# Four of 31 depthwise taps, and the eviction, moved from TensorE and ScalarE to VectorE

**Profile.** One profiled execution on the slowest core, in us unless ns is written; L12 is line 12 of the kernel. 1 busy time (PEld: TensorE's weight loads), 2 busy tenths in 40 slices (PEclk: granted clock), 3 DMA queues, 4 the chain that ended last, 5 costly groups with the idle time before them and its releaser, 6 DMA issues.

```text
span 2757.2 us, 40030 instructions; the slowest of 8 cores (2743.3 to 2757.2 us)
## 1 busy us (share of the span) xinstructions
PE 2477.9 (90%) x13592; PEld 1237.1 (45%) x13592; DVE 1148.4 (42%) x1796; ACT 1385.5 (50%) x1922; POOL 178.0 (6%) x253
## 2 busy tenths in 40 slices
PE   3799998899999999747769999999997999999995
PEld 1265554455555555423333333333333555555552
DVE  2521253554202520173655557666547452024204
ACT  2721364554113621354659999899955551133112
POOL 1000000011000000302320000000000000000000
PEclk9899999999999999968889999999998999999998
DMA  9254104499534652543100000000132564346532
GB/s 198 79 130 69 21 12 85 134 160 200 102 54 94 134 118 49 82 132 84 39 20 1 1 1 1 1 1 1 31 84 103 128 153 90 55 94 152 97 58 107
DMA packets 60322, 217.48 MB, mean 79 GB/s; under 512 B 6112, under 2 KB 26944, under 8 KB 55008
## 3 DMA queue, kind: packets, MB, share of 16 engines
q0 software_dynamic: 28496, 109.56, 24.3%
q1 hardware_dynamic: 31632, 105.37, 11.8%
HBM read 277.69 MB, written 43.06 MB: 116 GB/s over the span
## 4 chain that ended last, share of the span: by engine, by line
PE 77%; DVE 9%; DMA 5%; issue 4%; ACT 3%; POOL 1%; SPq 0%; DVEq 0%; ACTq 0%; POOLq 0%
PE psum L623 27%; PE psum L644 13%; PE psum L901 10%; PE psum L919 9%; PE psum L689 5%; PE psum L597 3%; PE psum L729 3%; DVE ntmp L1303 2%; PE psum L540 2%; DVE xblk L1306 2%; PE psum L674 2%; DMA awb<-ada_w 1%; DVE ntmp L1635 1%; DVE ntmp L1333 1%; PE psum L739 1%
## 5 line engine op out<-in xcount | busy, mean ns | idle before, releaser
L623 PE MATMUL psum<-HB,wgu 128*128 128x512 bf16 (+1 forms) x4224 | 768.9, 343 | 0.0
L1277 ACT ACTIVATE pT<-psum 128x1024 bf16<-128x1024 f32 (+1 forms) x608 | 560.1, 999 | 32.1 <-PE psum L901 27.2
L623 PEld LDWEIGHTS psum<-HB,wgu 128*128 128x128 bf16 x4224 | 411.3, 98 | 346.9
L1391 DVE TENSOR_TENSOR actb<-psum,tmpf 128x512 bf16<-128x512 f32 (+1 forms) x264 | 158.5, 601 | 669.1 <-PE psum L623 591.8
L1064 ACT ACTIVATE tmpf<-psum 128x512 f32<-128x512 f32 (+1 forms) x264 | 138.0, 523 | 412.8 <-PE psum L623 412.4
L1635 DVE RECIPROCAL ntmp<-psum 64x512 f32<-64x512 f32 x80 | 268.4, 3355 | 158.2 <-PE psum L919 157.4
L644 PE MATMUL psum<-actb,wdb 128*128 128x512 bf16 (+1 forms) x1716 | 310.2, 344 | 0.0
L644 PEld LDWEIGHTS psum<-actb,wdb 128*128 128x128 bf16 x1716 | 167.9, 98 | 141.2
L1073 ACT ACTIVATE HB<-psum 128x512 bf16<-128x512 f32 (+1 forms) x96 | 50.4, 525 | 320.9 <-PE psum L644 320.9
L1303 DVE SCALAR_TENSOR_TENSOR ntmp<-HB,Gcoef,nrs 128x512 f32<-128x512 bf16 (+1 forms) x168 | 111.8, 666 | 231.4 <-ACT nrs L986 203.0
L901 PE MATMUL psum<-HB,KM 96*128 96x512 bf16 (+1 forms) x608 | 176.9, 371 | 5.7 <-issue 4.2
(11 more groups left out here) (209 smaller groups left out, 2424.4 us busy)
## 6 DMA issues: line engine op xcount, KB each, us to landing
wgu<-wgu POOLq DMA_DIRECT2D x88, 512.0 KB, 7.0
x_scr<-xblk SPq DMA_DIRECT2D x12, 2048.0 KB, 9.5
xblk<-x_scr SPq DMA_DIRECT2D x12, 2048.0 KB, 11.7
wdb<-wdn POOLq DMA_DIRECT2D x26, 704.0 KB, 7.7
xblk<-x SPq DMA_DIRECT2D x8, 2048.0 KB, 10.2
awb<-ada_w POOLq DMA_DIRECT2D x24, 512.0 KB, 13.3
awbx<-ada_w POOLq DMA_DIRECT2D x24, 512.0 KB, 13.4
x_scr<-xblk SPq DMA_DIRECT2D x6, 1024.0 KB, 10.8
```

The costliest lines, as they stand in the source:

```text
L623: i = pe.matmul(ps[b][:, :n], wgu[s][:, kc, half * 128:(half + 1) * 128], HB[gi][:, kc, lt:lt + n], start=(kc == 0), stop=(kc == 7))
L1277: act.activation(pT[u % 4][:, :, :n], psum[:, b:b + 2, :n], AF.Exp, scale=0.125 if HEADS[j][0] == "g" else 96.0 ** -0.5).then_inc(*pe_x.in ...
L1391: dve.tensor_tensor(actb[:, hc, lt:lt + n], ps[bk.of[("u", l, hc, gt)]][:, :n], tmpf[t_i % 4][:, :n], ALU.mult).then_inc(*hid.inc((l, hc, ...
```

**Starting point.**

| what | us |
|---|---|
| median of 3 runs | 2757.05 |
| the runs | 2756.38 to 3133.92 |
| profiled execution, its time | 2758.72 |
| profiled execution, span of its slowest core | 2757.2 |
| TensorE matmuls busy | 2477.9 (90%) |
| VectorE busy | 1148.4 (42%) |
| ScalarE busy | 1385.5 (50%) |
| window 163 to 305 us (31-tap convolution): TensorE busy | 142.0 of 142.0 |
| the same window: VectorE busy | 17.1 |
| the same window: ScalarE busy | 15.1 |

**Computes.**

```python
CF_WIDTH = D_MODEL // 2     # 512 channels
CF_KERNEL = 31

def _depthwise_conv(x, w):
    width = w.shape[0]
    pad = (width - 1) // 2
    return lax.conv_general_dilated(x, w[:, None, :].astype(x.dtype), window_strides=(1,),
                                    padding=[(pad, width - 1 - pad)],
                                    dimension_numbers=("NWC", "WIO", "NWC"),
                                    feature_group_count=x.shape[-1])

def _conv_mixers(h, w_in, sc_w, cf_b_in, cf_dw_w, cf_dw_b, cf_ln_g, cf_ln_b, w_out, b_out):
    u = h @ w_in
    ...
    z = ub[..., :CF_WIDTH] * jax.nn.sigmoid(ub[..., CF_WIDTH:])
    z = _depthwise_conv(z, cf_dw_w) + cf_dw_b
    z = jax.nn.silu(_layernorm(z, cf_ln_g, cf_ln_b))
    return jnp.concatenate([ya, z], axis=-1) @ w_out + b_out
```

**Change tried.** TensorE sums 27 of the 31 taps. For the other four VectorE multiplies a window of `zpad` by the tap's column of weights, adds three more in the same way into a float32 buffer, and takes the finished sum out of PSUM together with bias and buffer, one block behind its own taps. Only 27 tap matrices are made for a group. ScalarE's evictions are gone; before the next stage writes `tmpf`, ScalarE waits for VectorE's last eviction.

```diff
+PE_TAPS = 27
@@ TensorE
-                for j in range(31):
+                for j in range(PE_TAPS):
                     i = pe.matmul(ps[b][:, :n], (dg, dgo)[ci % 2][:, j, :], zpad[ci][:, p0 + j:p0 + j + n],
-                                  start=(j == 0), stop=(j == 30))
+                                  start=(j == 0), stop=(j == PE_TAPS - 1))
                 i.then_inc(*dwm.inc((ci, bi)))
                 side.tick()
@@ ScalarE
         for ci in range(4):
             for bi, (gt, grp, lt, n, v) in enumerate(CONV_BLOCKS):
-                act.wait_ge(*dwm.at((ci, bi)))
-                act.activation(cat0[:, 4 + ci, gt:gt + n], ps[bk.of[("dw", ci, bi)]][:, :n], AF.Identity, bias=cv("dwb", ci), scale=1.0
-                               ).then_inc(*dwv.inc((ci, bi)))
                 side.tick()
...
+        act.wait_ge(*dwv.at((3, last)))
@@ VectorE
         def taps(ci):
-            for j in range(31):
+            for j in range(PE_TAPS):
                 dve.tensor_scalar((dg, dgo)[ci % 2][:, j, :], ident_b[:], cv("dww", j * 4 + ci), None, ALU.mult
...
+        def evict31(ci, bi):
+            (gt, grp, lt, n, v) = CONV_BLOCKS[bi]
+            dve.wait_ge(*dwm.at((ci, bi)))
+            dve.wait_ge(*dwa.at((ci, bi, 30)))
+            dve.scalar_tensor_tensor(cat0[:, 4 + ci, gt:gt + n], ps[bk.of[("dw", ci, bi)]][:, :n], cv("dwb", ci),
+                                     tmpf[bi % 2][:, :n], ALU.add, ALU.add).then_inc(*dwv.inc((ci, bi)))
         for ci in range(4):
             for bi in range(last + 1):
+                (gt, grp, lt, n, v) = CONV_BLOCKS[bi]
+                t = tmpf[bi % 2][:, :n]
+                if bi >= 2 or ci:
+                    dve.wait_ge(*dwv.at((ci, bi - 2) if bi >= 2 else (ci - 1, last - 1 + bi)))
+                for j in range(PE_TAPS, 31):
+                    z = zpad[ci][:, PADS31[bi] - 15 + j:PADS31[bi] - 15 + j + n]
+                    if j == PE_TAPS:
+                        dve.wait_ge(*zg.at((ci, last)))
+                        dve.tensor_scalar(t, z, cv("dww", j * 4 + ci), None, ALU.mult).then_inc(*dwa.inc((ci, bi, j)))
+                    else:
+                        dve.wait_ge(*dwa.at((ci, bi, j - 1)))
+                        dve.scalar_tensor_tensor(t, z, cv("dww", j * 4 + ci), t, ALU.mult, ALU.add).then_inc(*dwa.inc((ci, bi, j)))
+                if bi:
+                    evict31(ci, bi - 1)
                 side.tick()
+            evict31(ci, last)
             if ci < 3:
                 dve.wait_ge(*dwm.at((ci, last)))
```

More of the change, by code:

```diff
@@ L410, in build_pass @@
     dwv = sig("conv31_evacuated")
+    dwa = sig("conv31_own_taps")
     lnm = sig("ln_summed")
```

**After the run.** New time over old: 0.9943, so faster.

| what | before | after |
|---|---|---|
| median, us | 2756.72 | 2741.08 |
| profiled execution, time | 2758.72 | 2740.16 |
| profiled execution, spans of the eight cores, mean | 2750.4 | 2735.3 |
| TensorE matmuls in the 31-tap stage | 744 | 648 |

The ratio is 0.9943, 95% interval 0.9920 to 0.9965, that is 10 to 22 us less; the medians differ by 15.6 us.

What follows compares the result with a forecast made beforehand. The prediction took TensorE's matmul count to bound the 31-tap stage, with VectorE's added work hidden beside it: 2757.05 - 17.4 = 2739.6 us. It predicted 2740 us, 8 times in 10 between 2734 and 2747 us.

Steps and rivals of the forecast that it cites:

- the stage is paced by the number of matmuls: 31-tap convolution: TensorE alone sets the pace at full clock; 4 of 31 matmuls fewer per block saves 17.4 us.
- VectorE's added work would lie beside TensorE's: 31-tap stage: per 128-channel group VectorE needs about 26 us, against TensorE's 29.4 us without riders, 31.7 us with six.
- The size of that work: 31-tap stage: five VectorE passes per block, about 3.8 us wide and 2.4 us narrow, plus 0.23 us for a rider.
- ScalarE's evictions were off the path and free nothing: 31-tap stage: taking the evictions from ScalarE was claimed to save no time.
- one late eviction at the stage's end would not be waited for: End of 31-tap stage: one narrow VectorE eviction, while TensorE has 6.9 us of projections that wait for neither eviction.
- VectorE could become the limit if its cost for a block doubled: 31-tap stage: passes of about 1.5 us make VectorE pace wide blocks at 7.8 us, ending near 2775 us; no separate chance.
- the sets made inside the 31-tap stage: 31-tap stage: VectorE's tap matrices, counted per group at 27/31 of 5.1 us within its about 26 us.
- the whole gain would reach the end: After the 31-tap stage: nothing later depends on absolute time, so all 17.4 us should come off the kernel's time.

**Why the prediction was right.**

The main cause of the gain is that TensorE, which fills the 31-tap stage without a gap, has 96 of its 744 convolution matmuls less: the stage fell from 140.9 to 123.5 us on every core, by 17.4 us. With all 31 taps put back on TensorE and only the evictions left on VectorE, the stage was 140.9 us again and the time that of the kernel before, ratio 0.9999 (0.9988 to 1.0010).

- That the stage is paced by the number of matmuls, and that 4/31 of its blocks' 134.9 us, 17.4 us, would come off: right to the tenth. The kernel's median fell by 15.6 us, from 2756.72 to 2741.08 us, 0.57%; 2740 us had been predicted.
- That VectorE's added work would lie beside TensorE's: right. VectorE's busy time in the stage rose from 16.9 to 86.4 us of 123.7, and with its four taps left out of the sum, 57 us less of its work, the stage was the same 123.5 us.
- The size of that work was put a little high. About 26 us to a group of 128 channels were forecast; it was 19 to 24 us. Five passes had been priced at 752 ns for a wide block (512 columns); four of them took 747 to 751 ns, but the first tap, a pass with only one tensor operand, took 488 ns. A wide block's cycle on VectorE came to 3.9 us, against TensorE's 5.86 us and the 0.38 us of the small modulation matmuls slipped in behind it (a rider).
- That ScalarE's evictions were off the path and free nothing: right. In the run with all 31 taps on TensorE and the evictions on VectorE, ScalarE had 0.47 us of work left in the stage and no stretch was shorter.
- That one late eviction at the stage's end would not be waited for: right. The projections behind follow at once, and their stretch stayed at 125.5 us.
- That VectorE could become the limit if its cost for a block doubled, the way to a slower kernel: it did not happen here, but the mechanism is real. With eight taps on VectorE and 23 on TensorE a wide block took 7.3 us on VectorE against 5.0 us on TensorE, and the kernel 2781.0 us in its one execution, 17.6 us above the kernel before on the same chip. What held TensorE up there were PSUM banks that VectorE freed late.
- One term was missing. In the gated-unit stage in front, VectorE makes two sets of tap matrices, and the chain of waits passes through them; the prediction counted only the sets made inside the 31-tap stage, and those as work off the path. Four matrices less in each of the two sets, at about 0.16 us apiece (5.1 us for 31), are 1.3 us; the stretch fell from 101.9 to 100.4 us, was 101.9 us with 31 matrices and VectorE's eviction, 100.6 us with 27 matrices and four taps left out, and 99.0 us with 23 matrices. So it follows the matrices.
- That the whole gain would reach the end, since nothing later depends on absolute time: not shown. The two terms together, 18.9 us, are more than the 15.6 us by which the median fell, though the interval of the ratio, 10 to 22 us, holds both. In the profiled executions the spans fell by 15.1 us on the mean of the cores, from 2750.4 to 2735.3 us, so some 4 us were lost in the stages behind, which the change does not touch; these are single executions of either kernel. Of these 1.6 us lie in the first FFN, as far as its riders go: 167.4 us against 165.8 us. It was 165.8 us with VectorE's eviction alone, 166.5 us with the four taps left out and 166.0 us with eight taps on VectorE, so it does not go with the number of taps. What causes these microseconds is not settled.
- That the forecast of 2740 us came within 1.1 us of the median is in part luck: the gain that it missed in front and the loss behind have opposite signs.

**What to carry to other kernels.**

Work moved from a saturated engine to an idle one is worth what it takes off the first, for as long as the second's whole cycle for a block, with the other jobs in its queue, stays below the first's. Compare the two slopes: here a moved tap takes 0.22 us off TensorE's wide block (6.72 / 31) and puts 0.82 us on VectorE's (2.46 us for three), so four taps paid and eight lost. An estimate from the two slopes and the cycles with four taps, 6.2 us on TensorE with its rider and 3.9 us on VectorE, puts the crossing for wide blocks near six taps, which was not tried. If an engine takes a sum out of PSUM anyway, let that same pass add its own share: it cost no more than the plain eviction (747 against 750 ns).

**What the runs showed of the hardware that was not expected.**

A pass of one bf16 tensor with a column of weights into float32, all in SBUF (`tensor_scalar`), took 488 ns for 512 columns and 376 ns for 256, thus 112 ns for 256 columns more; the passes with two tensors (`scalar_tensor_tensor`) took 751 and 484 ns, thus 267 ns for 256 columns more. The Trainium skill, "VectorE: DVE Perf Modes", section "The perf-mode tier table", lets `tensor_scalar` run in faster modes than `tensor_tensor` has, and caps what reads PSUM; the trace agrees in the order, since `tensor_scalar` out of PSUM, float32 to bf16, took 750 ns for 512 columns with all 31 taps on TensorE.

Once VectorE held TensorE up, TensorE's clock fell too. With eight taps on VectorE, core 3 (window, its length, busy us of each engine with its instructions, granted clock, DMA share, GB/s):

```profile
159.00:303.00 144.00, 116.83 (x814) 62.63 (x811) 125.55 (x277) 0.47 (x1) 7.98 (x15) 0.92 0.41 70
303.00:330.00 27.00, 16.13 (x42) 5.22 (x43) 22.52 (x39) 0.71 (x2) 0.00 (x0) 0.68 0.00 0
318.00:324.00 6.00, 4.08 (x10) 1.28 (x11) 4.56 (x11) 0.00 (x0) 0.00 (x0) 0.50 0.00 0
```

TensorE was granted 1.00 in this stage with four taps, where it had no gap. Here, where it stood still for up to 5.0 us at a time, it was granted 0.92, and 0.68 from 303 to 330 us, while it went from one freed bank to the next. From 318 to 324 us, among waits of up to 4.0 us, it was granted 0.50, the lower level of 1.2 GHz. The Trainium skill, "TensorE: Matmul & The Clock Gate", section "Part 1: The HAM clock gate", says that "the default state is throttled, and activity releases the throttle"; the trace agrees, with 1.00 where TensorE had no gap and 0.68 where it kept standing still.
